# SyncE's loop over the sample batches written out, with the next page numbers loaded between raw pages and dilated keys

## The chip, the core and the metric

The kernel runs on one core of a Trainium2 chip. The metric is device time in microseconds (us) of one execution. The engines that matter here are TensorE (PE in the profile, PEld for its weight loads), VectorE (DVE), ScalarE (ACT), GpSimd (POOL), and SyncE (SP), which only issues DMAs and waits. SyncE's transfers go through one hardware queue (q1 in the profile), ScalarE's through another (q10); both are served by the same 16 DMA engines.

## The reference

Two layers of a hybrid decoder are applied to a prompt (512 rows) and to eight sample sequences ("batches") of eight new tokens each, with 2048 cached positions. Every layer runs a sparse attention (compressed, selected and window branches) and a dilated attention, joins them in an output projection, and applies an MLP. For the samples, in outline:

```python
kvc    = _compress(concat([pool_cmp[page_table], kv_c]), pe, w1, w2)   # raw pages -> compressed tokens
blocks = _sel_blocks(concat([pool_sel[page_table], kv_s]))             # pages of the selected branch
o_cmp, o_sel = _nsa_global(q_a, pos, kvc, blocks, slopes_a)
o_win  = _window_sample(q_a, concat([buf_win, kv_w]), n_win, slopes_a)
o_dil  = _dilated_sample(q_b, concat([buf_dil, kv_b]), n_dil, slopes_b)
```

`page_table` (8 x 16 integers) says for each batch which 16 pages of each cache are its own. A page of one cache is 128 KB in the form that is loaded here, so each batch needs 2 MB of "raw" pages (`cache_kv_cmp`) and 2 MB of "selected" pages (`cache_kv_sel`), and besides them 1280 + 1024 + 1024 KB of dilated keys, 512 KB of window tiles and 3328 KB of dilated values.

## The kernel before

A loop over the two layers runs on every engine (`Fori(0, DEPTH)`, the variable `l`). In each layer come the projection of all rows, the attention of the prompt, the eight batches one after the other, and then 36 units of the output projection and the MLP.

**TensorE's batch** (`batch`, L1412, the same order in all of them; the loop is at L1584). It begins with dilated scores (L1426), which need the first two tiles of dilated keys (`kda_ld`, `kdb_ld`), then scores of the compressed tokens and the window (L1454 to L1465), then the scores of the selected pages (L1480), before which it waits for all 16 selected pages (`sel_ld`). Behind these comes the last class of dilated scores (L1426 again), for which a third part of the keys has to be there, then transposes and products of the probabilities with the values (window at L1506, dilated values at L1534, selected values at L1559). Between and behind these stands the compression of the NEXT batch's raw pages (`compress`, L1358): its first products come some 21 us after the batch's begin, and its last one ends the batch and raises `h_full`, which says that the raw buffer is free.

**ScalarE** issues the third part of the dilated keys itself (L780) into the place of the first, once TensorE has read that (`kda_used`).

**SyncE's batch** (L529 to L545) loads what the next batch needs, in this order: 

- `page_numbers(b + 1)` (L479): 16 integers are read from the table in SBUF into registers of SyncE, one after the other. Their instructions carry L480.
- a wait for `h_full` of this batch, then `load_raw` (L489; the DMAs carry L483): 16 DMAs of 128 KB.
- a wait for the dilated scores of this batch (`td_full`), then `load_dilated_k` (L500 to L502): two DMAs.
- waits for this batch's window product and dilated output (`win_pv`, `od_full`), then `load_window` (L498) and `load_dilated_v` (L505, two DMAs).
- a wait for this batch's sparse output (`oa_full`), then `load_selected` (L493, again L483): 16 DMAs of 128 KB, with the same 16 page numbers.

Here a "first batch" of a layer is batch 0, during which SyncE loads for batch 1. SyncE is in order: whatever stands behind a wait, a read of the table or a DMA that finds its queue full, waits with it. In this part the loop over the batches is a loop on the engine (`sp.Fori`), so the address of each table entry is worked out from the loop's register. After the last batch SyncE issues the first weights of the units (L556), which wait for `h_full` of batch 7.

Of the kernel before, what the change touches and what calls it, by code (L numbers as in the profile page):

```python
# [32 lines left out]
NB, NS = 8, 8  # L33
# [155 lines left out]
def build(nc, i, o):  # L189
    ctx = ExitStack()  # L190
    with ctx:
# [221 lines left out]
        def _(sp):  # L413
# [10 lines left out]
            with sp.Fori(0, DEPTH) as l:  # L424
# [54 lines left out]
                def page_numbers(b):  # L479
                    return [sp.value_load(pages[0:1, ds(b * NPG + g, 1)], min_val=0, max_val=POOL - 1) for g in range(NPG)]  # L480

                def page_rows(page, g, cache, dst, sem):
                    sp.dma_start(dst[:, g, :], i[cache][L, ds(page, 1)].rearrange("o q p f -> (o q p) f")).then_inc(  # L483
                        sem.sem, 16)
# [4 lines left out]
                def load_raw(page, groups):  # L489
                    for g in groups:  # L490
                        page_rows(page[g], g, "cache_kv_cmp", raw.rearrange("p (g f) -> p g f", g=NPG), raw_ld)

                def load_selected(page):  # L493
                    for g in range(NPG):
                        page_rows(page[g], g, "cache_kv_sel", kvsel, sel_ld)

                def load_window(b):
                    sp.dma_start(kw_sb, of_batch("window_tiles", b)).then_inc(win_ld.sem, 16)  # L498

                def load_dilated_k(b):  # L500
                    sp.dma_start(kda, of_batch("dilated_k", b)[:, 0:ND_A, :]).then_inc(kda_ld.sem, 16)
                    sp.dma_start(kdb, of_batch("dilated_k", b)[:, ND_A:ND_A + 4, :]).then_inc(kdb_ld.sem, 16)  # L502

                def load_dilated_v(b, a, z):
                    sp.dma_start(vd[:, a:z, :], of_batch("dilated_v", b)[:, a:z, :]).then_inc(vd_ld.sem, 16)  # L505
# [5 lines left out]
                page = page_numbers(0)  # L511
# [14 lines left out]
                load_dilated_k(0)  # L526
                load_window(0)
                load_dilated_v(0, ND_TILES - 1, ND_TILES)
                with sp.Fori(0, NB - 1) as b:  # L529
                    it = l * NB + b  # L530
                    page = page_numbers(b + 1)
                    sp.wait_ge(h_full.sem, h_full.at(it, 2))
                    sp.sem_inc(waits_taken_sp, 1)
                    load_raw(page, range(NPG))
                    sp.wait_ge(td_full.sem, td_full.at(it, TD_SD + 1))
                    load_dilated_k(b + 1)
                    sp.wait_ge(win_pv.sem, win_pv.at(it, 1))
                    sp.wait_ge(od_full.sem, od_full.at(it, 1))
                    load_window(b + 1)
                    load_dilated_v(b + 1, 0, ND_TILES - 1)  # L540
                    load_dilated_v(b + 1, ND_TILES - 1, ND_TILES)
                    sp.wait_ge(oa_full.sem, oa_full.at(it, 1))
                    sp.sem_inc(waits_taken_sp, 1)
                    load_selected(page)


                for n in range(NU):
# [1688 lines left out]
```

## Time and profile before

| | |
|---|---|
| time of the runs, median of 3 | 2328.37 us (2328.33 to 2331.82) |
| the profiled execution's own time | 2330.11 us |
| its span on the core | 2328.2 us |
| mean granted clock of TensorE | 0.994 |
| TensorE busy | 2238.4 us (96%) |
| VectorE, ScalarE, GpSimd busy | 897.8, 566.9, 646.7 us |
| bytes moved by DMA | 448.19 MB, mean 193 GB/s |

The span is the time on the core from the first to the last instruction of the program; the 1.9 us beside it lie around the program. SyncE has no busy time in this account, as its instructions only wait, compute addresses and issue; they are seen in the timeline and in the rows by source line. A row of the timeline for a DMA gives when its issue began and how long issuing took, not when the data was there; the time to landing is told by the rows by line.

### The profile page before, as it was taken

What the parts mean: (1) busy time and instruction counts of PE and PEld (TensorE: products, weight loads), DVE (VectorE), ACT (ScalarE), POOL (GpSimd) and SP (SyncE); (2) the same over time, 40 slices, a digit from 0 to 9 for tenths busy, and PEclk for the clock granted to TensorE, in tenths of its full rate; (3) what the DMA queues carried; (4) which work ended last, traced back from release to release, by engine and by line L of the source; (5) the groups of instructions that cost most, each with busy time, mean ns of one, the idle gap of its engine ahead of it and who ended that gap; (6) DMA issues with size and microseconds to landing.
All of it is one profiled execution on the core that took longest, in us unless ns stands there. A gap on an engine that the chain in (4) does not pass through costs nothing.

```text
span 2328.2 us, 43538 instructions
## 1 busy us (share of the span) xinstructions
PE 2238.4 (96%) x13592; PEld 1599.4 (69%) x13592; DVE 897.8 (39%) x2384; ACT 566.9 (24%) x1356; POOL 646.7 (28%) x719
## 2 busy tenths in 40 slices
PE   7999999999999999999999999999999899999998
PEld 4545567676766777777745455777676677777776
DVE  2013754343344222336510157434344522233374
ACT  2102651111123412220211046311111233221202
POOL 0002760101043443444100047410102424343340
PEclk9999999999999999999999999999999999999999
DMA  9633017888864444454375410388878545444441
GB/s 355 247 140 96 1 55 272 310 287 297 295 253 155 183 168 169 174 204 181 116 271 199 150 48 0 141 305 284 307 283 292 224 152 185 171 185 169 168 169 41
DMA packets 128818, 448.19 MB, mean 193 GB/s; under 512 B 17953, under 2 KB 89890, under 8 KB 107554
## 3 DMA queue, kind: packets, MB, share of 16 engines
q1 hardware_dynamic: 118768, 416.45, 48.8%
q10 hardware_dynamic: 9906, 29.98, 3.7%
q8 instruction: 71, 1.16, 0.2%
q14 instruction: 73, 0.60, 0.1%
HBM read 435.76 MB, written 152.57 MB: 253 GB/s over the span
## 4 chain that ended last, share of the span: by engine, by line
PE 89%; DVE 4%; issue 4%; POOL 1%; ACT 1%; DMA 1%; DVEq 0%; SPq 0%; POOLq 0%; ACTq 0%
PE bank L1062 39%; PE bank L1145 14%; PE bank L1358 10%; PE bank L1426 3%; PE bank L1534 3%; PE bank L1293 2%; PE bank L1325 2%; PE bank L1305 2%; PE bank L1158 1%; PE bank L1480 1%; PE bank L1559 1%; POOL zone L919 1%; PE bank L1506 1%; PE bank L1536 1%; PE bank L1543 1%
## 5 line engine op out<-in xcount | busy, mean ns | idle before, releaser
L1062 PE MATMUL bank<-zone,ring 128*128 128x288 f32 x1664 | 424.8, 407 | 9.0 <-DVE zone L1697 6.4
L1062 PEld LDWEIGHTS bank<-zone,ring 128*128 128x128 f32 x1664 | 314.8, 190 | 102.0 <-DVE zone L1697 11.8
L1062 PE MATMUL bank<-zone,w 128*128 128x288 f32 x1408 | 353.5, 406 | 0.0
L1145 PE MATMUL bank<-ring,hT 128*128 128x512 f32 (+2 forms) x800 | 330.1, 566 | 6.5 <-ACTq L749 5.0
L1062 PEld LDWEIGHTS bank<-zone,w 128*128 128x128 f32 x1408 | 267.5, 190 | 73.9
L1145 PEld LDWEIGHTS bank<-ring,hT 128*128 128x128 f32 (+1 forms) x800 | 147.5, 189 | 158.2 <-issue 147.1
L873 POOL TENSOR_TENSOR w<-ring 128x512 f32<-128x512 f32 x72 | 95.5, 1327 | 544.3 <-PE bank L1062 309.4
L1358 PE MATMUL bank<-ring,w 128*128 128x128 f32 x2048 | 242.5, 277 | 0.0
L1358 PEld LDWEIGHTS bank<-ring,w 128*128 128x128 f32 x2048 | 233.0, 192 | 4.0 <-issue 3.8
L611 ACT COPY zone<-bank 128x288 f32<-128x288 f32 x72 | 28.7, 398 | 559.8 <-PE bank L1062 559.8
L986 POOL TENSOR_TENSOR zone<-constants,stat 128x1024 f32<-128x1024 f32 x16 | 30.3, 1896 | 455.2 <-DVE stat L2056 455.2
L1062 PE MATMUL bank<-xT,ring 128*128 128x288 f32 x512 | 136.8, 411 | 1.1 <-ACT zone L611 1.1
L1062 PEld LDWEIGHTS bank<-xT,ring 128*128 128x128 f32 x512 | 98.1, 193 | 29.4 <-ACT zone L611 2.0
L876 POOL TENSOR_TENSOR w<-w,ring 128x512 f32<-128x512 f32 x72 | 109.5, 1520 | 13.4 <-POOL w L873 13.4
L704 ACT ACTIVATE zone<-zone,stat 128x128 f32<-128x128 f32 (+1 forms) x192 | 106.2, 555 | 27.5 <-DVE stat L1841 27.1
L1841 DVE CUSTOM_DVE_ANT_0 zone<-bank,zone 128x128 f32<-128x128 f32 (+1 forms) x192 | 86.1, 486 | 57.6 <-PE bank L1293 48.8
L603 ACT ACTIVATE ring<-ring,gains 128x256 f32<-128x256 f32 x256 | 105.2, 494 | 0.0
L880 POOL TENSOR_TENSOR w<-ring,w 128x512 f32<-128x512 f32 x72 | 100.3, 1393 | 12.9 <-POOL ring L877 10.5
L904 POOL COPY zone<-zone 128x128 f32<-128x128 f32 (+1 forms) x24 | 9.6, 399 | 336.5 <-ACT zone L676 336.5
L877 POOL TENSOR_TENSOR ring<-ring 128x512 f32<-128x512 f32 x72 | 95.9, 1333 | 0.0
L916 POOL TENSOR_SCALAR zone<-zone,sm,stat 128x128 f32<-128x128 f32 (+3 forms) x128 | 84.3, 670 | 36.4 <-DVE sm L1852 32.4
L1305 PEld LDWEIGHTS bank<-c_ident,zone 128*128 128x128 f32 x480 | 51.2, 142 | 53.4 <-issue 50.6
(256 smaller groups left out, 2768.9 us busy)
## 6 DMA issues: line engine op xcount, KB each, us to landing
out_dil_s<-in_state_kv_dil SPq DMA_DIRECT2D x48, 2720.0 KB, 12.1
ring<-in_w_units SPq DMA_DIRECT2D x72, 1024.0 KB, 4.8
zone<-in_dilated_v SPq DMA_DIRECT2D x16, 3072.0 KB, 12.3
ring<-in_cache_kv_cmp SPq DMA_DIRECT2D x256, 128.0 KB, 2.2
ring<-in_cache_kv_sel SPq DMA_DIRECT2D x256, 128.0 KB, 6.3
ring<-in_w_in SPq DMA_DIRECT2D x10, 2048.0 KB, 8.1
zone<-in_dilated_k SPq DMA_DIRECT2D x16, 1280.0 KB, 5.8
zone<-in_dilated_k SPq DMA_DIRECT2D x16, 1024.0 KB, 7.9
```

The costliest lines, as they stand in the source:

```text
L603: last = nc.scalar.activation(w_[:, h, k], w_[:, h, k], ACT.Copy, scale=gain_of(l * 2 + 1, 4 * h + k))
L704: nc.scalar.activation(p_sb[:, slot, k, 0:w], p_sb[:, slot, k, 0:w], ACT.Exp, scale=-1.0, bias=stat[:, 16 + at:17 + at], accum_out=stat[:, ...
L873: nc.gpsimd.tensor_tensor(c_[:, 0], w_[:, 2], w_[:, 3], ALU.add).then_inc(s_comb.sem, 1)
L876: nc.gpsimd.tensor_tensor(c_[:, 1], c_[:, 0], w_[:, 0], ALU.subtract).then_inc(s_comb.sem, 1)
L877: nc.gpsimd.tensor_tensor(w_[:, 2], w_[:, 0], w_[:, 2], ALU.subtract).then_inc(s_comb.sem, 1)
L880: nc.gpsimd.tensor_tensor(c_[:, 2], w_[:, 1], c_[:, 1], ALU.subtract).then_inc(s_comb.sem, 1)
L916: last = nc.gpsimd.tensor_scalar(p, p, inverse, p_gate[:, m % 4, k, 1 + m // 4:2 + m // 4], ALU.mult, ALU.mult)
L1062: last = mm(dst[:, 0:HALF], lhs[:, k, :], rhs(k), start=first and k == 0, stop=(k == 3), skip_group_check=True)
L1145: last = mm(dst, hT[:, k, t * P:t * P + ROWS[t]], ring[:, n % 2, k * CH:k * CH + width], start=start and k == 0, stop=stop and k == KT - 1)
L1305: last = tr(bank[4 + k][:, c * P:(c + 1) * P], p_sb[:, slot, k, c * P:(c + 1) * P], ident[:])
L1358: last = mm(out[:, k, first:first + P], w1[:, s, j, :], rawt[:, :, s, k, j % 8, :], start=(j == 0 and k == 0), stop=(j == 15 and k == 1), ...
L1841: V.tensor_tensor_reduce(p_sb[:, slot, k, 0:w], bank[2 * (m % 2) + k][:, 0:w], (p_bias if m < STEPS_A else p_biasd)[:, k, SEQ - w:SEQ], -1 ...
```

## The change

SyncE's loop over the seven batches is no longer a loop on the engine but is written out seven times, so that the batch number is a constant in each. The page numbers of batch 1 are read ahead of the first copy. In copy b, after the raw pages of batch b+1 have been issued, the page numbers of batch b+2 are read into a second set of registers (in all copies but the last), and only then come the wait for `td_full` and the dilated keys. At the end of the copy the second set takes the place of the first. No other engine's code changes; which DMAs there are, their order, and every wait stay as they were.

```diff
                 load_dilated_v(0, ND_TILES - 1, ND_TILES)
-                with sp.Fori(0, NB - 1) as b:
+                page = page_numbers(1)
+                for b in range(NB - 1):
                     it = l * NB + b
-                    page = page_numbers(b + 1)
                     sp.wait_ge(h_full.sem, h_full.at(it, 2))
                     sp.sem_inc(waits_taken_sp, 1)
                     load_raw(page, range(NPG))
+                    later = page_numbers(b + 2) if b + 2 < NB else None
                     sp.wait_ge(td_full.sem, td_full.at(it, TD_SD + 1))
                     load_dilated_k(b + 1)
                     sp.wait_ge(win_pv.sem, win_pv.at(it, 1))
                     sp.wait_ge(od_full.sem, od_full.at(it, 1))
                     load_window(b + 1)
                     load_dilated_v(b + 1, 0, ND_TILES - 1)
                     load_dilated_v(b + 1, ND_TILES - 1, ND_TILES)
                     sp.wait_ge(oa_full.sem, oa_full.at(it, 1))
                     sp.sem_inc(waits_taken_sp, 1)
                     load_selected(page)
+                    page = later
```

## Rows read from the trace of the kernel before

**Rows 1.** The page: busy time by engine, and the chain by engine.
```profile
PE 2238.4 (96%) x13592; PEld 1599.4 (69%) x13592; DVE 897.8 (39%) x2384; ACT 566.9 (24%) x1356; POOL 646.7 (28%) x719
...
PE 89%; DVE 4%; issue 4%; POOL 1%; ACT 1%; DMA 1%; DVEq 0%; SPq 0%; POOLq 0%; ACTq 0%
```

**Rows 2.** TensorE's waits: us in total, times, longest.
```profile
PE bank L1426 <- DMA zone<-in_dilated_k: 5.2, 2, 2.7
```

**Rows 3.** Timeline of SyncE, layer 0, batch 0: start, duration of issuing.
```profile
354.98 0.37 SPq L505 DMA_DIRECT2D zone<-in_dilated_v  x1
366.56 8.82 SPq L483 DMA_DIRECT2D ring<-in_cache_kv_cmp  x16
375.73 0.67 SPq L501 DMA_DIRECT2D zone<-in_dilated_k  x1
...
384.24 10.71 SPq L483 DMA_DIRECT2D ring<-in_cache_kv_sel  x16
```

**Rows 4.** Reads of the page table by line: ns min/median/max, first to last start.
```profile
L480 SPq TENSOR_LOAD <-pages x16: 261/267/492, 175.0 to 183.6; - x16
...
L480 SPq TENSOR_LOAD <-pages x16: 262/264/276, 395.6 to 405.3; - x16
```

**Rows 5.** Timeline of SyncE: the raw pages behind the two reads of rows 4.
```profile
184.40 10.17 SPq L483 DMA_DIRECT2D ring<-in_cache_kv_cmp  x16
...
406.27 0.91 SPq L483 DMA_DIRECT2D ring<-in_cache_kv_cmp  x2
```

**Rows 6.** Timeline of TensorE, layer 0, batch 1; in brackets idle time before.
```profile
405.01 1.94 PE L1480 MATMUL bank<-ring,q_s 128*64 128x512 f32 x8
...
407.47 1.08 PE L1426 MATMUL bank<-zone 128*32 128x128 f32 x32
...
409.65 1.06 PE L1506 MATMUL bank<-zone 128*64 128x128 f32 x8 [0.66 <-ACT zone L795]
```

**Rows 7.** Layer 0, batch 0: the last selected page, by line.
```profile
L483 SPq DMA_DIRECT2D ring<-in_cache_kv_sel x1: 382/382/382, 394.6 to 394.6; - x1
...
DMA to landing us min/median/max: 5.9/5.9/5.9
```

**Rows 8.** Layer 1: SyncE in batch 0, its last selected page, TensorE in batch 1.
```profile
1518.00 0.33 SPq L501 DMA_DIRECT2D zone<-in_dilated_k  x1
...
L483 SPq DMA_DIRECT2D ring<-in_cache_kv_sel x1: 381/381/381, 1537.8 to 1537.8; - x1
...
DMA to landing us min/median/max: 5.3/5.3/5.3
...
1548.73 1.94 PE L1480 MATMUL bank<-ring,q_s 128*64 128x512 f32 x8
```

**Rows 9.** ScalarE's third part of the keys: batch 1's issue, landing of all 16.
```profile
400.77 0.36 ACTq L780 DMA_DIRECT2D zone<-in_dilated_k  x1
...
DMA to landing us min/median/max: 4.7/4.9/5.0
```

**Rows 10.** DMA queues (packets, MB, share): two in 27:31 us, one in 394:398 us.
```profile
q10 hardware_dynamic: 66, 1.33, 79.2%
q1 hardware_dynamic: 68, 0.18, 13.9%
...
q1 hardware_dynamic: 1528, 1.39, 109.3%
```

**Rows 11.** Layer 0, SyncE in batches 1 and 3: keys and selected pages.
```profile
415.44 0.33 SPq L501 DMA_DIRECT2D zone<-in_dilated_k  x1
...
423.49 9.90 SPq L483 DMA_DIRECT2D ring<-in_cache_kv_sel  x16
...
492.34 0.33 SPq L501 DMA_DIRECT2D zone<-in_dilated_k  x1
```

**Rows 12.** Timeline of TensorE, layer 0, batches 3 and 4.
```profile
476.89 2.07 PE L1426 MATMUL bank<-zone 128*128 128x128 f32 x40
...
522.74 1.94 PE L1480 MATMUL bank<-ring,q_s 128*64 128x512 f32 x8
```

## The prediction

> **What bounds the kernel now.** I read the page first: TensorE is busy for 2238.4 us and holds 89% of the chain that ends last, SyncE's queue 0% [rows 1]. A change on SyncE can therefore only count where TensorE waits for a DMA that SyncE issued. TensorE's list of waits has one such entry in the whole batch stage, 5.2 us in two pieces, one in each layer, for the first dilated keys ahead of batch 0 [rows 2]. These keys are issued ahead of everything that the change touches. So there is nothing in the batches for an earlier load to win back; what remains to be found is what gets later, and how much room it had.
>
> Next I read SyncE's timeline beside the rows of the table reads. In the loop the 16 reads start from 395.6 to 405.3 and the first raw page goes out at 406.27, so SyncE spends 10.7 us on them [rows 4, 5], while TensorE's first use of the raw pages is far behind. With a constant batch number, as ahead of the layer's very first raw pages, the first read starts at 175.0 and the raw page goes out at 184.40, 9.4 us; its first read took 492 ns where 267 is the median [rows 4, 5], so 9.2 us is the price of a set in written-out code.
>
> **The change part by part.** The first batch of layer 0 decides, and the path to TensorE is this.
>
> Values of batch 0 are issued by 354.98 + 0.37 = 355.35 [rows 3]. The reads of batch 1's numbers follow, as before, but at 9.2 us instead of 11.2 (355.35 to 366.56): raw pages at 364.6, 1.9 us earlier. Their issuing takes 8.8 us [rows 3], to 373.4. Now come the reads of batch 2's numbers, 9.2 us with the little that follows them: the dilated keys of batch 1 go out at 382.6 instead of 375.73. That is 6.9 us later, the term from which the rest follows. Window and values of batch 1 go right behind, as their waits have ended by then (before, the selected pages behind them went out at 384.24 [rows 3], so their last wait had ended by that time too); the selected pages start at about 385.3.
>
> From the issue of the keys to the landing of the last selected page the queue is never empty: the last page was issued at 394.57 and landed 5.9 us later, at 400.5 [rows 7], 24.7 us behind the keys [rows 3]; in batch 1 it was about 415.44 to 433.0 + 5.9, 23.4 us [rows 11], and in layer 1 1518.00 to 1537.8 + 5.3, 25.1 us [rows 8]. While the selected pages move alone, the queue has its engines full, 109% by the row [rows 10]. So the run of transfers can't be compressed; it moves as a block. In both first batches the keys were issued right behind raw pages still under way (0.67 us of issuing in batch 0 of layer 0, 0.33 where nothing held it up [rows 3, 11]); with 9 us of reads between, they find an empty queue. I take 23.8 us, nearer to batch 1's 23.4, and keep 23.4 and 25.0 as ends. Landing: 382.6 + 23.8 = 406.4.
>
> Into this falls ScalarE's third part of the keys, issued at 400.77 [rows 9]. Before, the selected pages had landed by 400.5 and the two never met. Now they do. Where both queues were loaded, in 27:31 us, they moved 66 and 68 packets: one each in turn, although those of q10 were 1.33 MB and those of q1 0.18 MB [rows 10]. The third keys are 128 pieces of 8 KB, a selected page 128 of 1 KB, so the keys pass nearly undisturbed and the pages stand. 1.33 MB in 79.2% of 4 us is 0.42 MB per us; the keys' 1.05 MB then hold up the pages for 2.5 us. Landing of the last selected page: 408.9.
>
> TensorE wants it at 405.01 [rows 6] and waits 3.9 us. Of this it gets 0.66 us back at L1506, where it waited for ScalarE's window probabilities [rows 6], whose scores are ahead of the stall. Net 3.2 us. The later waits within the batch hang on products behind the stall and shift with it.
>
> Layer 1: keys at 1518.00 + 6.9 = 1524.9, landing at 1524.9 + 23.8 + 2.5 = 1551.2, wanted at 1548.73 [rows 8]: 2.5 us, less 0.7, net 1.8 us.
>
> Knock-on in batch 2. SyncE is done with the selected pages of batch 1 at about 402 (19.2 us behind the keys, as before [rows 3]), later than the end of batch 0; raw pages queue behind them, to about 412, the reads follow, and the keys of batch 2 go out at about 421.3 instead of 415.44 [rows 11]. Plus 23.8: 445.1. TensorE wants the pages at 405.01 + 39.24 + 3.2 = 447.5 (a batch is 39.24 long, a third of 522.74 - 405.01 [rows 6, 12]); but ScalarE's keys go out at 400.77 + 39.24 + 3.2 = 443.2 and may meet the last of them, which would cost up to 2.5 us. This gives 0 to 1 us in layer 0 and 0 to 1.7 in layer 1; I take 0.3 each.
>
> From batch 3 on nothing is late. In batch 3 the keys now go out at 476.89 + 0.3 + 8.9 + 9.2 = 495.3 instead of 492.34 [rows 11, 12], 3 us later, and the last selected page lands at 519.1, wanted at 522.74 [rows 12]: 3.6 us of room, and ScalarE's keys (400.77 + 3 x 39.24 = 518.5) come only when the pages are through. Window tiles and values were issued behind 496.87 by their own waits anyway (in that batch TensorE uses them after 520). If this cover were gone, each us would count in ten batches.
>
> What is saved costs nothing and gives nothing: seven jumps a layer, and 1.5 us less in every set of reads, are time of SyncE alone. The raw pages go out 6 us earlier in each batch from 3 on, but TensorE never waited for them [rows 2].
>
> Sum: 3.2 + 1.8 + 0.6 = 5.6 us. On the profiled execution's own 2330.11 us (span 2328.2 and 1.9 around it) this makes 2335.7; that execution lies 1.7 us above the median of the runs, 2328.37, so the forecast for the median is 2334.0. Bounds: with 23.4 and no knock-on 4.2 us; with 25.0 and the knock-on 9.5 us.
>
> A rule on the reads speaks against the change more than the rows do. The read itself takes 261 to 492 ns, 267 in the median [rows 4]. The Trainium skill, DMA: Bandwidth & Descriptors, section Latency and other measured facts, gives `tensor_load` a floor of about 600 ns. By that each read would be 0.33 us longer, a set 5.3 us, and the estimate for the keys of batch 1 17.5 us late instead of 6.9, for the sum some 26 us. The trace does not agree, and its figure is the one used.
>
> **The rivals.**
>
> A, not slower: the third keys pass beside the pages at no cost to these. The stall is then 406.4 - 405.01 - 0.66 = 0.7 us in layer 0 and none in layer 1: +0.7, 2329.1. It decides from the point where keys plus run end before 405.7, which they all but do; the sum lives on the 2.5 us. For it speaks that no row shows selected pages and the third keys together; against it the 66 to 68 packets [rows 10]. The other form of it is that the written-out code reads faster than the set ahead of the layer, by 3 us or more; nothing speaks for that.
>
> B, the reads are no cheaper than in the loop (they need as many address instructions, or registers run short with two sets of 16): keys of batch 1 at 375.4 + 10.7 = 386.1, the pages at 412.4, net 6.7 us; layer 1 5.3 us; with a longer knock-on of 1 to 2 us each the sum is 15: 2343. For it: twice as many values are held. Against it: the constant form at 175 us is just this code.
>
> C, a collision in every batch. Raw pages now start when a batch begins, just ahead of the third keys, which they never met before. Those land 4.9 us after issue, 405.7, and are wanted at 407.47 [rows 6, 9]: 1.8 us of room. In turn by packets they lose some 0.4 us. In equal shares of bytes their 2.5 us would be 5.0, so 0.7 us late in ten batches: 7 us more, 2341. The packets of rows 10 speak against it. The Trainium skill, DMA: Bandwidth & Descriptors, section Queues, rings and completion order, says that an engine takes turns between queues by packets; by that rule C gets little, and the trace agrees where it shows both queues.
>
> D, faster: something of TensorE's 5.2 us for the first keys or of the raw pages' wait goes away. The first keys are ahead of the change, and no wait for raw pages is in the list; at most a few tenths from less crowded queues: 2328. The Trainium skill, Runtime: NRT & Kernel Launch, section Instruction fetch mechanics, says that a taken branch outside the two fetched pages stalls the engine; the trace shows 0.6 us between the last selected page (394.95) and the first read (395.6), and it is off the path in any case.
>
> E, the change has no effect that can be measured for another reason (the stall's time is given back by a gap I don't see): 2328.4.
>
> **How the numbers follow.** Forecast 0.55, A 0.18, B 0.08, C 0.07, D 0.05, E 0.07. A measurement of this kernel can tell about 0.2%, 4.7 us, from no change. The forecast's own range is 4.2 to 9.5 us, so about a tenth of it lies within the 0.2%. Slower: 0.50 + 0.08 + 0.07, less 0.04 for the rivals' own scatter, 0.61. Same: 0.05 + 0.18 + 0.07 and that scatter, 0.34. Faster: 0.05. The range goes from 2328.2 (A and E inside) to 2342 (C inside, B just out).
>
> **What would show it.** In the profile after: 16 reads with constant addresses taking 9.2 us, keys of batch 1 at about 382.6 in layer 0; a wait of TensorE at L1480 for the selected pages, twice, 3 to 4 and 2 to 3 us, and perhaps a small one in batch 2; no DMA wait from batch 3 on; the length of the later batches unchanged at 39.24 us. The gap at L1506 is gone in the stalled batch. Wrong would be: no wait at L1480 (A), one at the last dilated class in each batch (C), keys of batch 1 behind 385 (B), or a change of the batches' length.

## The result, and the profile after

The changed kernel takes 2344.76 us in the median of 4 runs (2340.54 to 2346.24), the kernel before 2329.94 us on the same chip (2328.33 to 2331.82). The ratio is 1.0062 with a 95% interval of 1.0049 to 1.0075: it is slower by some 14.8 us. The forecast was 2334.0 us with a range up to 2342.0. So the sign was right, the size two to three times too small, and the range missed it.

From here on "us after the first keys" counts from the issue of a layer's dilated keys of batch 0 (353.47 us in layer 0 of the kernel before, 357.52 after). This takes out the 4 us by which the changed kernel reached the batches of layer 0 late in its profiled execution; 2.9 of these lie at 229 us, where nothing was changed, and they are told of at the end.

The page after, its span, busy times and the shares of the chain (answering to [rows 1]):

```profile
span 2342.7 us, 43269 instructions
...
PE 2242.6 (96%) x13592; PEld 1601.3 (68%) x13592; DVE 900.7 (38%) x2384; ACT 567.2 (24%) x1356; POOL 647.8 (28%) x719
...
PE 86%; issue 4%; DVE 4%; SPq 2%; DMA 2%; POOL 1%; ACT 1%; DVEq 0%; POOLq 0%; ACTq 0%
```

TensorE has the same 13592 matmuls and is still the bound. But its share of the chain went from 89% to 86%, and SyncE's queue, which had 0%, now holds 2%. TensorE's waits say where this queue joined the path (answering to [rows 2]: total, times, longest; in all rows `bank` is where TensorE writes its results, `ring` holds the pages, `zone` the dilated keys, values and probabilities):

```profile
PE bank L1508 <- ACT zone L797: 10.5, 16, 0.7
...
PE bank L1428 <- DMA zone<-in_dilated_k: 6.6, 4, 2.8
PE bank L1482 <- DMA ring<-in_cache_kv_sel: 6.5, 2, 6.0
```

The third line is new: two waits for selected pages at L1482 (L1480 before; all engines behind SyncE's block stand two lines lower now). The second line had 2 waits and has 4: two small ones for the last class of dilated keys came on top. The first line shows that each of the 16 batches still pays its 0.65 us at the window values.

SyncE's timeline, layer 0, from the values of batch 0 to the keys of batch 2 (answering to [rows 3, 11]: start, duration of issuing):

```profile
359.04 0.39 SPq L505 DMA_DIRECT2D zone<-in_dilated_v  x1
...
369.01 9.84 SPq L483 DMA_DIRECT2D ring<-in_cache_kv_cmp  x16
...
387.94 0.33 SPq L501 DMA_DIRECT2D zone<-in_dilated_k  x1
...
390.89 16.04 SPq L483 DMA_DIRECT2D ring<-in_cache_kv_sel  x16
407.35 9.92 SPq L483 DMA_DIRECT2D ring<-in_cache_kv_cmp  x16
...
426.70 0.34 SPq L501 DMA_DIRECT2D zone<-in_dilated_k  x1
```

Between the raw pages, which end at 378.85, and the keys at 387.94 lie the 16 reads of batch 2's page numbers. The keys of batch 1 go out 30.42 us after the first keys, where they went out 22.26 us after them before. By line, the reads of that stretch, then the last selected page of batch 1 with who waits for it (answering to [rows 4, 7]):

```profile
L480 SPq TENSOR_LOAD <-pages x16: 262/266/273, 378.9 to 387.1; - x16
...
L483 SPq DMA_DIRECT2D ring<-in_cache_kv_sel x1: 381/381/381, 406.5 to 406.5; - x1
  PE bank L1482: 6.0, 1
DMA to landing us min/median/max: 8.4/8.4/8.4
```

The last page lands 8.4 us after its issue, where a page of batch 0 took 5.9 before: 406.5 + 8.4 = 414.9, 27.05 us behind its keys. TensorE's timeline shows what came of it (answering to [rows 6, 8, 12]; idle time before in brackets; the last line is layer 1, batch 1):

```profile
408.73 0.46 PE L1472 MATMUL bank<-zone,gs 64*128 64x128 f32 x2 [0.15 <-DVE gs L2042]
415.23 3.68 PE L1482 MATMUL bank<-ring,q_s 128*64 128x512 f32 x8 [5.99 <-DMA ring<-in_cache_kv_sel]
418.83 1.12 PE L1488 MATMUL bank<-w,zone 128*128 128x64 f32 x4
422.11 1.06 PE L1508 MATMUL bank<-zone 128*64 128x128 f32 x8 [0.65 <-ACT zone L797]
...
499.19 1.07 PE L1428 MATMUL bank<-zone 128*32 128x128 f32 x31 [0.68 <-DMA zone<-in_dilated_k]
...
1562.37 1.94 PE L1482 MATMUL bank<-ring,q_s 128*64 128x512 f32 x8 [0.52 <-DMA ring<-in_cache_kv_sel]
```

Three things are to be seen. TensorE stood for 5.99 us. The eight matmuls behind the stall then took 3.68 us, where they took 1.94 before. And the 0.65 us at L1508, some 7 us behind the stall, are still there. In layer 1 the wait for the selected pages was 0.52 us. The views of stretches around the stall name the second thing (duration; busy time of PE, PEld, DVE, ACT, POOL; then the granted clock, DMA share and GB/s):

```profile
395.00:409.00 14.00, 13.85 (x164) 12.17 (x163) 6.90 (x15) 1.71 (x5) 0.00 (x0) 1.00 1.03 403
409.00:415.20 6.20, 0.24 (x3) 0.06 (x2) 2.54 (x14) 1.07 (x3) 1.90 (x1) 0.84 1.04 369
415.20:420.00 4.80, 4.78 (x16) 1.89 (x20) 0.00 (x0) 0.01 (x1) 0.00 (x0) 0.50 0.88 279
420.00:440.00 20.00, 18.53 (x179) 12.89 (x179) 5.59 (x21) 4.00 (x10) 1.28 (x8) 1.00 0.64 257
```

The granted clock was 1.00 ahead of the stall (the level of 2.4 GHz), 0.50 behind it (1.2 GHz), and 1.00 again from 420. The record of the clock has it at one half for 6.83 us, from 413.2 on. TensorE was idle in the first two of these and worked at half speed in the rest. The stall costs 6.0 us and the clock another 2.2, which is the difference between the delay in front of the products and the delay of the batch's end.

### The profile page after: what moved, and what is told of

It reads as the page before. It is cut to its first block, busy times and chain, and to the rows that moved or that the text cites. A ratio compares the mean times of both kernels' runs of the same rounds, so it can differ in the third digit from the quotient of the medians.

```text
span 2342.7 us, 43269 instructions
## 1 busy us (share of the span) xinstructions
PE 2242.6 (96%) x13592; PEld 1601.3 (68%) x13592; DVE 900.7 (38%) x2384; ACT 567.2 (24%) x1356; POOL 647.8 (28%) x719
## 4 chain that ended last, share of the span: by engine, by line
PE 86%; issue 4%; DVE 4%; SPq 2%; DMA 2%; POOL 1%; ACT 1%; DVEq 0%; POOLq 0%; ACTq 0%
PE bank L1064 39%; PE bank L1147 14%; PE bank L1360 9%; PE bank L1536 3%; PE bank L1295 2%; PE bank L1428 2%; PE bank L1327 2%; PE bank L1307 2%; PE bank L1160 1%; PE bank L1561 1%; PE bank L1482 1%; POOL zone L921 1%; SPq L483 1%; DMA zone<-in_dilated_k 1%; PE bank L1508 1%
## 5 line engine op out<-in xcount | busy, mean ns | idle before, releaser
L1064 PEld LDWEIGHTS bank<-zone,ring 128*128 128x128 f32 x1664 | 314.8, 190 | 102.6 <-DVE zone L1699 12.5
L988 POOL TENSOR_TENSOR zone<-constants,stat 128x1024 f32<-128x1024 f32 x16 | 30.4, 1898 | 456.5 <-DVE stat L2058 456.5
L878 POOL TENSOR_TENSOR w<-w,ring 128x512 f32<-128x512 f32 x72 | 109.6, 1522 | 13.4 <-POOL w L875 13.4
L706 ACT ACTIVATE zone<-zone,stat 128x128 f32<-128x128 f32 (+1 forms) x192 | 106.2, 555 | 27.5 <-DVE stat L1843 27.1
```

The lines of the kernel that those rows point to most:

```text
L706: nc.scalar.activation(p_sb[:, slot, k, 0:w], p_sb[:, slot, k, 0:w], ACT.Exp, scale=-1.0, bias=stat[:, 16 + at:17 + at], accum_out=stat[:, ...
L878: nc.gpsimd.tensor_tensor(c_[:, 1], c_[:, 0], w_[:, 0], ALU.subtract).then_inc(s_comb.sem, 1)
L1064: last = mm(dst[:, 0:HALF], lhs[:, k, :], rhs(k), start=first and k == 0, stop=(k == 3), skip_group_check=True)
```

## The experiments

Each edit is against the changed kernel. Ratios are to the kernel before, run between them on the same chip. The first four kernels shared one chip, the next four another, the last four a third; across these groups only ratios, or times as differences to the kernel before, are compared.

**The written-out code alone.** The reads stay where they were, ahead of the raw pages.

```
-                page = page_numbers(1)
                 for b in range(NB - 1):
+                    page = page_numbers(b + 1)
...
-                    later = page_numbers(b + 2) if b + 2 < NB else None
...
-                    page = later
```

> The loop is written out, but each copy reads its page numbers where the loop did, ahead of the wait for h_full. Theory 1 (what costs is that the dilated keys of batch 1 go out 7 to 8 us later in each layer, so that the selected pages of batch 1 come late and TensorE, idle for 6 us, runs at half clock behind it): no wait of TensorE for selected pages, the time of the kernel before within 0.2% (2328 to 2333). Theory 2 (written-out code costs by itself: fetching, longer address work): most of the 14 us stay, 2340 or more. Reads should take 9.2 us a set instead of 10.7.

Measured: 2332.23 us (11 runs), ratio 1.0008 with 1.0000 to 1.0017. Keys of batch 1 went out 21.53 us after the first keys (22.26 before), TensorE never waited for selected pages, and its only wait for a DMA in the batches was that for the first keys: 

```profile
PE bank L1426 <- DMA zone<-in_dilated_k: 5.4, 2, 2.8
```

So writing the loop out costs at most some 4 us and probably about 2; the loss lies in the place of the reads.

**Where the reads are in one copy only.** In the first kernel, copy 0 is as before (reads ahead of the raw pages, none behind) and the later copies read early. In the second, only copy 0 reads early.

```
# e3: every copy but the first
-                    later = page_numbers(b + 2) if b + 2 < NB else None
+                    later = page_numbers(b + 2) if 0 < b < NB - 2 else None
...
-                    page = later
+                    page = later if b else page_numbers(2)
```

```
# e4: the first copy alone
-                    later = page_numbers(b + 2) if b + 2 < NB else None
+                    later = page_numbers(b + 2) if b == 0 else None
...
-                    page = later
+                    page = later if b == 0 else page_numbers(b + 2) if b + 2 < NB else None
```

> As the changed kernel, but in copy 0 alone the page numbers of batch 2 are read at the end, behind the selected pages, as before the change. Theory 1: no stall at the selected scores of batch 1, time as before the change, 2328 to 2333. Theory 3 (a collision of raw pages with ScalarE's third keys in every batch, at least several of them): from batch 2 on it is unchanged, so 4 us or more stay, 2334 to 2340, with waits at the last class of dilated scores in several batches.

> The other half: only in copy 0 are the page numbers of batch 2 read between the raw pages and the dilated keys; all later copies read theirs at the end. Theory 1: the stall of the changed kernel stands (5 to 6 us in layer 0, 0.5 to 3 in layer 1, and half clock behind the long one), time 2340 to 2345. Theory 3: 2330 to 2336, as the collisions of later batches are gone.

Measured: 2343.03 us (5 runs), ratio 1.0063 (1.0050 to 1.0076), for the kernel without the edit in its first copy, and 2341.91 us (6 runs), 1.0056 (1.0042 to 1.0069), for the one with it in the first copy alone. The second is as expected: the first copy alone brings nearly the whole loss, with a wait of 6.5 us at L1482 in layer 0 and 0.5 in layer 1:

```profile
PE bank L1482 <- DMA ring<-in_cache_kv_sel: 7.0, 2, 6.5
```

The first was expected to be free of loss and was not. TensorE's timeline in batch 2 of that kernel:

```profile
451.18 3.68 PE L1482 MATMUL bank<-ring,q_s 128*64 128x512 f32 x8 [4.74 <-DMA ring<-in_cache_kv_sel]
```

And SyncE's timeline ahead of it:

```profile
386.41 10.70 SPq L483 DMA_DIRECT2D ring<-in_cache_kv_sel  x16
...
406.71 8.98 SPq L483 DMA_DIRECT2D ring<-in_cache_kv_cmp  x16
...
425.12 0.34 SPq L501 DMA_DIRECT2D zone<-in_dilated_k  x1
```

The stall moved with the edit, from batch 1 to batch 2 (4.74 us, in layer 1 3.69, with the same half clock behind it). The reason is in SyncE's rows. The selected pages of batch 1 end at 397.1; a set of reads follows, and the raw pages go out at 406.71; another set of reads follows, and the keys go out at 425.12. Whichever copy is the first to read early has two sets of reads between the keys before it and its own keys: the set that its own raw pages need, and the set for the batch behind. In the copies after it there is one set again, ahead of the keys instead of ahead of the raw pages, and the raw pages start 6 to 7 us earlier to make up for most of it. This is one cost for each layer, wherever the order changes, and not a cost of each batch. In the changed kernel the transition falls into copy 0, where the raw pages of batch 1 could start no earlier than behind the layer's first loads.

**Half of a set of reads between raw pages and keys.** The other half goes behind the last values (`page_numbers` takes the part of the set that it reads as a second argument).

```
-                    later = page_numbers(b + 2) if b + 2 < NB else None
+                    later = page_numbers(b + 2, range(NPG // 2)) if b + 2 < NB else None
...
                     load_dilated_v(b + 1, ND_TILES - 1, ND_TILES)
+                    later = later + page_numbers(b + 2, range(NPG // 2, NPG)) if b + 2 < NB else None
```

> As the changed kernel, but in each copy 8 of the 16 reads stand between raw pages and keys and 8 behind the dilated values. Theory 1: keys of batch 1 about 3 us later than before the change instead of 8, selected pages of batch 1 land before TensorE wants them or at most 1 us behind, no half clock there: 2328 to 2334. If instead every us of delay of SyncE counts in proportion: half of 14 us, 2337.

Measured: 2331.35 us (11 runs), ratio 1.0009 (1.0000 to 1.0018). The keys of batch 1 went out 26.1 and 25.9 us after the first keys, the last selected page landed at 50.9 and 50.4, and TensorE, which wants it at 51.7 and 52.9, did not wait for it. The path from reads to stall thus has a threshold: the first 4.6 us of delay are free, as the rows of the kernel before say (the last page lands 46.97 us after the first keys, TensorE wants it at 51.55) [rows 3, 6, 7].

This order isn't free of every wait, though. TensorE's waits for dilated keys, and the longer of the two new ones:

```profile
PE bank L1429 <- DMA zone<-in_dilated_k: 7.3, 4, 2.6
...
1592.67 1.08 PE L1429 MATMUL bank<-zone 128*32 128x128 f32 x32 [1.21 <-DMA zone<-in_dilated_k]
```

ScalarE's third keys landed 7.6 and 7.8 us after their issue there, and TensorE waited for them 0.92 us in batch 1 of layer 0 and 1.21 us in batch 2 of layer 1. Behind the second wait the clock was at one half for 10.24 us, and that batch was 5.2 us longer than the others. This was the slowest of the 11 executions (2334.45 us), and the median doesn't show it.

**One cause at a time: the room in front, the third keys, the idle time.** The first of four kernels takes one of the two sets of copy 0 out of the way, by reading batch 1's numbers ahead of the layer's first keys, where SyncE waits anyway.

```
+                page = page_numbers(1)
                 sp.wait_ge(og_d.sem, og_d.at(l, ROUNDS))
...
-                page = page_numbers(1)
                 for b in range(NB - 1):
```

> The changed kernel with one line moved: the page numbers of batch 1 are read ahead of SyncE's wait for the prompt's last pair (og_d), where it is idle for some 30 us, instead of ahead of copy 0. Theory 1b (formed on the run with copy 0 as before, where the stall moved to batch 2: the loss arises in the one copy that reads twice, once ahead of the raw pages and once behind them, so that its keys go out 8 to 10 us late; in every later copy the raw pages have moved up by as much): in layer 0 the raw pages of batch 1 go out some 9 us earlier, its keys at about the old time, no wait for selected pages, time as before the change, 2328 to 2334. Rival (reads between raw pages and keys cost in each batch, by whatever they meet there): 2338 or more.

Measured: 2339.21 us (9 runs), ratio 1.0034 (1.0021 to 1.0048). The expectation was 2328 to 2334 and missed. The stall at the selected pages went, as all theories had it: the keys of batch 1 left 21.1 us after the first and the pages landed at 50.8. But a new wait stood in batch 0. SyncE's timeline in that kernel, layer 0:

```profile
352.25 0.34 SPq L501 DMA_DIRECT2D zone<-in_dilated_k  x1
...
355.44 8.83 SPq L483 DMA_DIRECT2D ring<-in_cache_kv_cmp  x16
...
373.37 0.33 SPq L501 DMA_DIRECT2D zone<-in_dilated_k  x1
```

TensorE's timeline there:

```profile
369.37 1.08 PE L1428 MATMUL bank<-zone 128*32 128x128 f32 x32 [2.25 <-DMA zone<-in_dilated_k]
...
371.74 1.94 PE L1508 MATMUL bank<-zone 128*64 128x128 f32 x8 [0.65 <-ACT zone L797]
```

The landing of all of ScalarE's third keys, by line:

```profile
DMA to landing us min/median/max: 5.2/5.8/9.2
```

And the stretch behind the wait (duration, busy times, granted clock, DMA share, GB/s):

```profile
370.50:380.00 9.50, 8.03 (x31) 3.79 (x31) 2.93 (x13) 1.87 (x6) 1.13 (x7) 0.50 0.60 228
```

The raw pages of batch 1 now went out 3.2 us after the first keys and stood in the queues when ScalarE issued the third keys of batch 0, which landed 9.0 us later instead of 4.9. TensorE waited 2.25 us for them (2.36 in layer 1), and the clock was at one half for 10.24 us from 370.5 on: the eight matmuls at L1508 took 1.94 us instead of 1.06. From the selected scores of batch 0 to those of batch 1 it is 45.5 us instead of 39.24: 6.2 us lost, of which 2.25 are the wait itself and 4.0 the clock. A raw page loaded too early does harm to a load of another queue that is wanted at once.

The second kernel cuts the third keys to a quarter (three of four key tiles aren't loaded, so that the output differs).

```
-  act.dma_start(kda[:, 0:4, :], ... ND_A + 4:      ...)
+  act.dma_start(kda[:, 0:1, :], ... ND_A + 4:ND_A + 5 ...)
```

> The changed kernel, but ScalarE's third part of the keys is a quarter, one tile of four (256 KB), so that part of the dilated scores is computed from other data. If the third keys hold up the selected pages by their own transfer time (2.5 us), the stall at the selected scores of batch 1 in layer 0 shrinks by three quarters of that, from 6.0 to about 4.1 us. If they passed at no cost to the pages, it stays at 6.0. The total falls by 2 us or a little more, 2342.

Measured: 2337.51 us (7 runs), ratio 1.0036 (1.0026 to 1.0047), between the kernel before and the changed one. In layer 1 the selected pages landed 25.3 us behind their keys, where whole third keys in the way made it 27.1: 1.8 us for three quarters, which bears out the 2.5 us that the prediction gave for all of them. TensorE still waited once, in layer 1, for 3.46 us, since the keys were nearly as late as ever (29.57 us after the first). In layer 0 the clock had fallen in batch 0, TensorE came at 54.4 and the pages had landed at 54.1, so the stall of 4.1 us that was expected there could not be seen. The third keys are a part of the stall, some 2.5 of 6.0 us, and not its cause. The time fell further than the 2342 us expected; the clock was at one half for 3.41 us behind the shorter stall, not 6.83, which is a part of that.

The third kernel lets TensorE do twelve idle products of the form of the selected scores ahead of its wait for the selected pages in batch 1 (a product of the code is two matmuls in the rows, so that the four products of the selected scores are the rows' eight); to have the place for it, TensorE's batches 0 and 1 are written out. The fourth is its control, written out in the same way with no such product.

```
-                def batch(it, more):
+                def batch(it, more, beside=0):
...
+                    for _ in range(beside):
+                        mm(bank[SC_BANK[SC_SEL]][low, :], q_a, kw_sb[:, :, 0:128], start=True, stop=True, ...)
...
-                with pe.Fori(0, NB - 1) as b:
+                batch(l * NB, True)
+                batch(l * NB + 1, True, 12)      # 0 in the control
+                with pe.Fori(2, NB - 1) as b:
```

> The changed kernel with TensorE's batches 0 and 1 written out ahead of its loop, and in batch 1, just ahead of the wait for the selected pages, 12 more products of 512 columns into a place that is overwritten next (5 to 6 us of work in each layer). Theory (the clock fell since TensorE was idle): granted clock 1.0 behind the stall, the 8 selected products take 1.94 us as before the change and not 3.7. Rival (the fall is tied to something else at that place, or only to the time): they take 3.7 here too. In layer 1, which hardly waited, the work is paid, so the total tells little: 2342 to 2349.

> Control of the run with the filled stall: TensorE's batches 0 and 1 written out, nothing added. Time and stall as in the changed kernel, 2341 to 2347, the selected products behind the stall at half clock (3.7 us).

Measured: 2349.92 us filled (4 runs), ratio 1.0086 (1.0069 to 1.0102); 2351.03 us in the control (4 runs), 1.0089 (1.0066 to 1.0112). Both lie above what was expected (2342 to 2349, and 2341 to 2347), and this pair settled nothing. In the filled kernel the clock had fallen in batch 0 already, in both layers, so that TensorE came to the idle products only 54.4 us after the first keys, when the pages had landed (54.3). There was no stall to fill; the products took some 10 us, and the selected scores began at 63.9. The control shows the pair of stall and clock once more, in a profile in which the clock had also fallen in batch 0 (359.0) and TensorE came later:

```profile
411.32 3.68 PE L1488 MATMUL bank<-ring,q_s 128*64 128x512 f32 x8 [2.99 <-DMA ring<-in_cache_kv_sel]
```

A stall of half the length has the same slow products behind it.

**The transition without its cost, and with double of it.** If two sets of reads in copy 0 are the cause, then one set there, with the sets of both batches 1 and 2 read ahead of the raw pages of batch 1, must be free; here one of the two lies ahead of the first keys, the other behind them.

```
+                page = page_numbers(1)
                 sp.wait_ge(og_d.sem, og_d.at(l, ROUNDS))
...
-                page = page_numbers(1)
+                later = page_numbers(2)
                 for b in range(NB - 1):
...
-                    later = page_numbers(b + 2) if b + 2 < NB else None
+                    later = (later if b == 0 else page_numbers(b + 2)) if b + 2 < NB else None
```

> The changed kernel, with the page numbers of batch 1 read ahead of SyncE's wait for the prompt's last pair, and those of batch 2 read ahead of copy 0's raw pages instead of behind them; copies 1 to 5 read between raw pages and keys as in the changed kernel. No copy now reads twice, and copy 0's raw pages go out as late as before the change (some 11 us behind the first keys), clear of ScalarE's third keys. Theory 1b: no wait for selected pages in any batch, no wait at the third keys in batch 0, time as before the change, 2328 to 2334. Rival (each copy's reads between raw pages and keys cost by meeting ScalarE's third keys in all later batches): waits at the last class of dilated scores in several batches, 2336 or more.

> The changed kernel once more, unaltered, for a second profile. Theory: in a layer in which the granted clock falls in batch 0, TensorE wants the selected pages of batch 1 54.5 us behind the issue of the first keys and the pages land there 54.7 behind, a stall of 0.5 us; in a layer without such a fall it wants them at 51.6, ScalarE's third keys meet the pages and these land at 57.5, a stall of 6 us with a fall of the clock at it. Time 2341 to 2346.

Measured: 2330.92 us (12 runs), ratio 1.0005 (0.9995 to 1.0016). This is the changed kernel in every copy but the first, and it costs nothing that can be told. SyncE's timeline in copy 0:

```profile
365.16 9.69 SPq L483 DMA_DIRECT2D ring<-in_cache_kv_cmp  x16
375.14 0.33 SPq L501 DMA_DIRECT2D zone<-in_dilated_k  x1
```

TensorE's only wait for a DMA in the batches, that for the first keys:

```profile
PE bank L1429 <- DMA zone<-in_dilated_k: 5.3, 2, 2.7
```

The changed kernel itself, unaltered, took 2346.46 us (6 runs), ratio 1.0066 (1.0050 to 1.0083). Its second profile (span 2345.7) has the stall in both layers in full:

```profile
PE bank L1482 <- DMA ring<-in_cache_kv_sel: 12.9, 2, 6.9
```

6.02 us in layer 0 and 6.89 in layer 1, each with the clock at one half behind it, 12.9 + 2 x 2.2 = 17.3 us. That this span is 17.5 us above the 2328.2 of before is near to it by luck: followed matmul by matmul, the execution also lost 2.8 us at a fall of the clock at 224.9 us and 3.0 at one at 1378.6, and gained about as much in other places (2.5 us in its first 26 us, and where the kernel before had falls at 1501.3 and 1863.1).

The last pair doubles the set behind the raw pages in copy 0 of both layers (and has TensorE's two batches written out), once with 18 products in front of the wait and once with none.

```
                     later = page_numbers(b + 2) if b + 2 < NB else None
+                    if b == 0:
+                        later = page_numbers(b + 2)
...
+                batch(l * NB + 1, True, 18)      # 0 in the other
```

> The changed kernel with TensorE's batches 0 and 1 written out and the page numbers of batch 2 read twice in copy 0 (16 more reads, 8.8 us). Theory 1b: keys of batch 1 another 8.8 us later, 39 us behind the first keys; the stall at the selected scores of batch 1 grows by 8.8 us in each layer, to 12 to 15 us, and a fall of the granted clock lies at it: 2358 to 2370. If stalls are given back later in the batch, less than 8 us per layer more than the run with two batches written out (2351).

> As the run with the reads twice, and in batch 1 ahead of the wait for the selected pages 18 more products of 512 columns into a place that is overwritten next, about 15 us of TensorE's work at full clock. Theory (the clock falls since TensorE idles): no wait for the selected pages or one under 2 us, granted clock 1.0 there, the 8 selected products in 1.94 us; the batch ends 2 to 3 us earlier in each layer than in the run without the filling, total 3 to 7 us below it. Rival (the fall has nothing to do with idling): the clock falls there too, and the total is the same or more.

Measured: 2365.54 us (4 runs) with none, ratio 1.0153 (1.0132 to 1.0173); 2361.40 us (4 runs) filled, 1.0127 (1.0105 to 1.0149). The dose works: keys of batch 1 left 39.9 and 39.8 us after the first (30.4 and 30.1 with a single set), the stalls were 13.64 and 14.81 us. The time is 19 us above the changed kernel's, and by the ratios some 15 us above that of the control, which has TensorE's two batches written out as well. With none, TensorE's waits for the selected pages:

```profile
PE bank L1490 <- DMA ring<-in_cache_kv_sel: 28.4, 2, 14.8
```

The stretch of layer 0 around the first of them:

```profile
405.00:425.00 20.00, 6.20 (x49) 2.56 (x47) 3.34 (x17) 1.34 (x4) 1.90 (x1) 0.66 1.02 364
```

And filled, TensorE's timeline (35 of the 36 matmuls of the 18 idle products; the selected scores begin at 420.61):

```profile
405.68 15.23 PE L1483 MATMUL bank<-zone,q_s 128*64 128x512 f32 x35
```

The same stretch, filled:

```profile
405.00:425.00 20.00, 19.84 (x89) 7.69 (x88) 2.98 (x16) 1.34 (x4) 1.94 (x2) 1.00 0.97 343
```

TensorE is busy throughout, at clock 1.00, in layer 1 too (1.00 against 0.81 from 1555 to 1580): with the idle time filled, the clock doesn't fall there, while the DMAs do the same. The filled kernel's profiled execution was its slowest (2368.25 us), with a stall of 3.6 us and a clock fall in batch 3; that wait was seen in this kernel alone, and why is open. The gain in the medians, 4.1 us, is near what two falls of 2.2 us would give, but the two intervals overlap, so the price is taken from the rows and not from this difference.

No version was below the kernel before. There is nothing to gain: TensorE has no wait for a raw page in any of these kernels, so early raw pages have no taker.

## Why the prediction was wrong, step by step

**The set of reads, 9.2 us: right.** The reads run from 378.9 to 387.1 and the keys follow at 387.94, 9.1 us behind the raw pages. Reads with constant addresses take 266 ns, as ahead of the layer. The Trainium skill, DMA: Bandwidth & Descriptors, section Latency and other measured facts, puts a floor of about 600 ns under such a read; the rows of both kernels disagree.

**The keys of batch 1: 1.3 us short.** The forecast was 6.9 us later than before, measured 8.2 in layer 0 and 7.6 in layer 1. One microsecond is the issuing of the raw pages, taken at 8.8 us and measured at 9.84 and 9.56: three of the 16 issues in layer 0 took 0.70, 0.80 and 0.51 us instead of 0.33, while ScalarE's third keys of batch 0 were moving.

**From the keys to the last selected page, 23.8 + 2.5 = 26.3 us: nearly right.** 27.05 in the first profile's layer 0, 27.48 and 27.13 in the second; 24.63 in layer 1 of the first, where the third keys were issued 2.7 us later after the first keys and hardly met the pages. With three quarters of the third keys gone it was 25.3. Rival A, that the keys pass beside the pages for nothing, fell on this. These two terms, 1.3 and 0.75 us short (2.05 together, and 3.9 + 2.05 = 5.95), are why the wait in layer 0 was 6.0 us and not 3.9.

**0.66 us given back at L1506: wrong.** The prediction took the probabilities for done because the window scores are ahead of the stall. The row stayed: in the batch with the stall the window product (L1506 before, L1508 after) has [0.65 <-ACT zone L797] as in all sixteen. What it waits for is ScalarE's copy of the *transposed* probabilities, and TensorE makes that transpose (L1501) behind the stall. The step looked at one link of the chain and stopped; the wait moved with the stall whole.

**The clock: not in the prediction at all.** Its sum had waits alone, and so put the loss behind a wait at nothing without a reason. All twelve stalls at the selected pages from 3.0 us up came with the granted clock at one half at their end and behind it, for 6.83 us where the stall was 3 to 7 us (3.41 us in one case, with a stall of 3.46). For the changed kernel this is 2.2 us for each stall. The products at 1.94 and 3.68 us show the rate; the filled stretch of the last kernel shows that it is the idle time that does it and not the load on the queues. The Trainium skill, TensorE: Matmul & The Clock Gate, section HAM oscillation — how this bites in real kernels, describes just this, matmuls that run slow behind waits for a DMA. The traces agree in all twelve of these stalls, and show the same behind some shorter waits (2.36, 2.25 and 1.21 us for the third keys).

**Layer 1: the wanted time was not what it seemed.** The 1548.73 of [rows 8] is 53.16 us after the first keys, and 51.55 in layer 0. Between them stands a fall of the clock in batch 0 of layer 1 of that execution (one half for 3.41 us from 1501.3 on, which [rows 8] don't show), right behind TensorE's wait of 2.67 us for the first keys [rows 2]. The wait of 2.58 us in layer 0 had no fall behind it. Without any such fall TensorE comes at 51.5 to 51.7 where its loop isn't altered. In the first profile after, it was 6.83 us long and TensorE came at 54.4: the pages were late by 0.52 us. In the second there was none, and the stall was 6.89. So whether the stall is 6 to 7 us or next to none depends on whether TensorE is held up earlier in the same batch. Against a layer with no fall at all, the first form costs 2.9 + 0.5 = 3.4 us and the second 6.9 + 2.2 = 9.1. The forecast for the layer was a net 1.8.

**The third keys against raw pages, 0.4 us (rival C): the size was wrong, the verdict half right.** All sixteen third parts of the changed kernel, by line:

```profile
L782 ACTq DMA_DIRECT2D zone<-in_dilated_k x16: 344/348/391, 365.6 to 1793.9; - x16
...
DMA to landing us min/median/max: 4.8/5.7/7.6
```

ScalarE's timeline has the issue of one of them:

```profile
404.97 0.36 ACTq L782 DMA_DIRECT2D zone<-in_dilated_k  x1
```

And the DMA queues, first from 405 to 408 us, then (the last two lines) from 409 to 411 (packets, MB, share):

```profile
q1 hardware_dynamic: 1153, 1.06, 109.3%
...
q10 hardware_dynamic: 88, 0.72, 88.0%
q1 hardware_dynamic: 96, 0.09, 13.4%
```

The landing took 4.8 to 7.6 us, where it was 4.7 to 5.0 before [rows 9]. In 405 to 408 q1 was alone: q10, which carries these keys, moved nothing, though its keys had been issued. In 409 to 411 it was under way and moved packet for packet with q1, as in [rows 10] and as the Trainium skill has it (DMA: Bandwidth & Descriptors, section Queues, rings and completion order). So the turn by packets is right and was not the whole: the first packet came 3.6 us after the issue instead of 1.0. In the batches this made one wait of 0.68 us, at 499.19, and one of 0.39 in layer 1, not ten of 0.7. The kernel with both sets ahead of the raw pages in copy 0 has the same later copies as the changed one; its profile has no such wait and its time is that of before. But the kernel with half a set shows that C can bite: one wait of 1.21 us there cost its batch 5.2 us with the clock. So C is rare, not impossible, and not seen in a median.

**The knock-on in batch 2: not there.** TensorE waited for nothing in it, against the 0.6 us allowed, and a batch without a wait is 39.24 us long as before. Rivals B, D and E didn't come: the reads were no dearer, no wait went, and the effect was there.

**Why the loss is the first batch's.** The prediction had this right in its numbers, 6.9 us later in batch 1 and 3 us from batch 3 on. The kernel with its first copy as before shows what it is bound to: to the copy in which the order changes. There the reads of two batches fall between the keys of one batch and those of the next.

**The account.** The two spans differ by 14.5 us. The stall of layer 0 with its clock gives 8.2, the small wait in it 0.7, layer 1's two waits 0.9: 9.8 us. The rest is in falls of the clock which the two executions had in other places, of which only differences count: 2.9 us from one of 6.83 us at 228.9 us, ahead of everything changed (0.76 granted in 222:236, where the kernel before had 1.00), 0.9 from the longer one in batch 0 of layer 1, 1.0 at the start, and -1.2 from one that before had (at 719.6) and after had not: 3.6 us, 13.4 of the 14.5 together. The remaining 1.1 us I can't place. A fall at that place also stood in the profile of the kernel with written-out code alone, whose time was at most some 4 us above that of before, so no more than that can be the change's price. The second profile has the full stall in both layers, 17.3 us with their clock, and other falls beside them that nearly cancel. How often the executions take the one or the other form isn't shown, as the changed kernel has two profiles.

## What to carry to other kernels

Before a load is moved ahead of another on a queue that issues in order, look at the copy in which the order changes, and not only at the steady one: it pays for the old place and the new one. Then compare with the room in front of the engine that is the bound, here 4.6 us, and price a stall of that engine by its length and by the clock that falls with it. A "wanted" time from one trace must be looked at for a chance delay ahead of it: read the granted clock of the stretch before using it as a deadline.

## What the runs showed of the hardware

**The clock falls with short idle times.** Waits of TensorE of 2.25 and 2.36 us (third keys of batch 0, in the kernel with reads ahead of the layer) were each followed by the clock at one half for 10.24 us and a further 4.0 us lost; so was one of 1.21 us (in the kernel with half a set of reads), while waits of 0.94 us and less for the third keys had no fall behind them. Twelve stalls of 3.0 to 14.8 us at the selected pages all had one. Those of 3.0 to 6.9 us: 6.83 us at one half (3.41 in one case), 2.2 us lost. Stalls of 13.6 and 14.8 us: 13.65 and 17.07 us, with much of that inside the stall. Filled with products, none. The wait of 2.5 to 3.0 us for the first keys, which every kernel has in both layers, came with a fall in 10 of the 28 layers profiled and without one in 18, so the length of the wait alone does not decide. Falls at 228.9 or 1378.6 us had no new wait ahead of them; what decides there is open.

**A DMA of a second queue starts the later, the more the first queue has in flight.** From the packets of the third keys of the kernels before and after: with no more than 2 of SyncE's DMAs in flight at the issue, the first packet comes 1.0 us later; with 4 to 8 in flight 1.2 to 1.7, with 10 2.6, with 13 3.6. The landing goes from 4.9 to 7.6 us, to 9.0 and 9.2 in the kernel that put raw pages next to the third keys of batch 0, and to 12.5 with the doubled reads. It is a correlation over one pair of queues; no run varied the depth alone.

**One issue can stand for microseconds behind the engine's own transfers.** SyncE's 16 selected pages took 10.71 us to issue before and 16.04 after; an issue that nothing holds up is 0.38 us. By line, the 16 of batch 1 in the changed kernel:

```profile
L483 SPq DMA_DIRECT2D ring<-in_cache_kv_sel x16: 332/387/8797, 390.9 to 406.5; - x16
```

One of them stood for 8.80 us, from 394.31 to 403.11, with 11 of SyncE's own DMAs in flight; in the kernel before the longest was 2.79 us. ScalarE's third keys went out only at 404.97, so it wasn't they that held it up. What differs is that the pages now follow the batch's keys by 2.95 us instead of 8.5, so that more of SyncE's own keys, window tiles and values is still ahead of them; that this is the cause wasn't varied alone. It costs SyncE's time only, but with it everything that SyncE has behind it.
